# Differential attention rebuilt: sum of the maps on GpSimd, weighing on two column halves, keys by heads, normalising by tokens

## The chip, the cores and the metric

The kernel runs on one core of one Trainium2 chip. The metric is the device time of one execution in microseconds. The kernel before takes 4533.56 us (median of 3 runs, 4523.8 to 4535.81).

## The reference

Two layers of a hybrid block: modulated layer norm, one input projection, three mixers side by side (gated linear attention, differential attention, sliding window attention), output projection, SwiGLU. 256 context tokens and 1024 latent ones, model width 1024. The change touches the differential attention alone: 4 heads, each with two maps of width 32 and values of width 64. Context queries see the 256 context keys, latent queries all 1280.

```python
def diff_attend(q, k, v, lam):
    s = jnp.einsum('bhctd,bhcmd->bhctm', q, k).astype(F32) * (DIFF_DH ** -0.5)
    p = jax.nn.softmax(s, axis=-1)
    w = p[:, :, 0] - lam * p[:, :, 1]
    return jnp.einsum('bhtm,bhmv->bhtv', w.astype(v.dtype), v)

def diff_output(o, g, lam_init):
    on = rms_norm(o, g) * (1.0 - lam_init)      # over the 64 values of a head
```

`lam` is exp(lq1·lk1) - exp(lq2·lk2) + lam_init, one number per layer.

## The kernel before

The program is a chain of blocks, each with its own instruction list for every engine, closed off against the next. `differential_attention` (L1596) runs once per layer, after the gated linear attention and before the sliding window attention. In the second layer it leaves the context queries out.

The work is cut into units: one head of one tile of 128 queries. A pair of tiles is 8 units (`UN`), and there are 4 latent pairs (32 units) in each layer and one context pair in the first. `staggered` (L96) writes the steps of a pair out: in step r every engine does, in a fixed order, its part of several units that are some steps apart (`live(lag)` is true where unit r - lag exists). Each engine's queue is strictly in this order; semaphores tie the engines together.

One unit passes through these operations (before):

- TensorE, L1723: the scores of map 0 and of map 1, into `SC[:, c]` (three banks each). A map's product waits for the exponential of the same map of the unit before.
- VectorE, L1852 and L1854: the maximum over the keys, and its negation.
- ScalarE, L1777: the exponential with the sum of its outputs (`den`).
- one step later VectorE, L1859 and L1861: the reciprocals of both sums, and one of them times -lambda; GpSimd, L1828: map 0 times its reciprocal; VectorE, L1867: map 1 times its factor, plus that: the weights `W`, 128 queries by 1280 keys.
- two steps later TensorE, L1710: ten transposes of `W` in three groups (3, 4, 3 tiles) through the two banks of `TR`; groups 0 and 2 share bank 0. ScalarE, L1785, copies each group to `WT`.
- three steps later TensorE, L1747: the weighing, ten products of V (64 columns stationary) with `WT` (128 columns moving), accumulated in `TR[:, 1]` on the partitions of this head; VectorE, L1872, copies the result to `oT`.

In fp32 a product shows as two matmul rows, a transpose as one.

The order of a step before, per engine. TensorE: scores of map 0 and 1 of unit r, groups 0, 1 and 2 of r-2, weighing of r-3. ScalarE: copy groups 0 and 1 of r-2, exponential 0 of r, copy group 2 of r-2, exponential 1 of r. VectorE: maximum 0 of r, reciprocals of r-1, maximum 1 of r, weights of r-1, output of r-3. GpSimd: its multiplication of r-1.

Ahead of the steps, all keys come in three DMAs (L1680) on SyncE, followed by the queries; GpSimd issues V, lambda's vectors, the norm's gain and the block mean. TensorE waits for these constants (L1697), turns V, and waits for all keys; VectorE computes lambda meanwhile. Behind the steps, the result is normalised head by head over the partitions: squares, a product with the block mean, square root, reciprocal over all columns, and one product (L1802 to L1880).

## Time and profile before

| | |
|---|---|
| median of 3 runs | 4533.56 us |
| the profiled execution | 4548.76 us |
| its span, first to last instruction | 4547.0 us |
| mean granted TensorE clock | 0.888 |
| PE / PEld busy | 3797.9 us (84%) / 3078.6 us (68%) |
| DVE, ACT, POOL busy | 1820.1, 1305.8, 1246.8 us |
| ten-transposes-and-weighing lines, L1710 and L1747 | 104.0 and 164.4 us busy |
| maxima, L1852, and exponentials, L1777 | 196.8 and 171.0 us busy |

Busy times are sums over the span. A busy PE says that matmul rows lie there, not that the array is at its peak. A granted clock of 1.00 is 2.4 GHz, 0.50 is 1.2 GHz. The differential attention lies between 783.5 and 1052 us and between 3149 and 3386 us of the span.

### The profile page before, as it was taken

The numbers are of one execution on the slowest core, as the hardware profiler recorded it, in microseconds if no ns is written. First come the engines' busy times: TensorE is split into PE (matmuls) and PEld (weight loads), VectorE is DVE, ScalarE is ACT, GpSimd is POOL, SyncE is SP. The second block draws the span as 40 slices with busy tenths as digits, with TensorE's granted clock in tenths as the row PEclk, the third lists the DMA queues.
The fourth block names the chain that finished last, engine by engine and source line by source line (L and its number), as shares of the span: only waits on it lengthen the run. The fifth ranks groups of instructions, "written<-read, shape, count | busy, mean of one in ns | idle before, by whom it ended". The sixth has DMA issues, their size and how long they took to land. (4 is left out here: it accounts for less than half of the span.)

```text
span 4547.0 us, 54135 instructions
## 1 busy us (share of the span) xinstructions
PE 3797.9 (84%) x20674; PEld 3078.6 (68%) x20674; DVE 1820.1 (40%) x2680; ACT 1305.8 (29%) x2275; POOL 1246.8 (27%) x877
## 2 busy tenths in 40 slices
PE   7899597795776999999976798696968669999992
PEld 1588487573655888888861687585747548888881
DVE  1104453696754121121228005543968552122215
ACT  2211332574633101111004211332747441111111
POOL 1211321121334323223223211321213243333332
PEclk9999676797988999999998899676989889999996
DMA  7423211203142111111115223202022321111112
GB/s 255 159 83 114 82 24 35 50 11 87 37 137 86 40 33 42 42 37 37 37 58 206 93 80 122 71 13 67 18 58 45 114 83 47 51 46 50 47 37 88
DMA packets 150767, 320.53 MB, mean 70 GB/s; under 512 B 11745, under 2 KB 72033, under 8 KB 150625
## 3 DMA queue, kind: packets, MB, share of 16 engines
q1 hardware_dynamic: 127944, 260.47, 18.4%
q10 hardware_dynamic: 18456, 44.07, 2.6%
q0 software_dynamic: 4224, 14.09, 1.1%
q8 instruction: 90, 1.47, 0.1%
q14 instruction: 53, 0.43, 0.0%
HBM read 250.20 MB, written 68.39 MB: 70 GB/s over the span
## 5 line engine op out<-in xcount | busy, mean ns | idle before, releaser
L1980 POOL TENSOR_TENSOR ffn_wlo<-ffn_raw,ffn_whi 128x1024 fp32r<-128x1024 f32 x132 | 314.6, 2390 | 800.6 <-ACT ffn_whi L1951 800.6
L2044 DVE TENSOR_TENSOR ffn_hid<-ffn_up,ffn_silu 128x512 f32<-128x512 f32 (+1 forms) x110 | 70.2, 638 | 1049.4 <-PE ffn_up L127 1023.2
L1951 ACT CAST ffn_whi<-ffn_raw 128x1024 fp32r<-128x1024 f32 x132 | 136.4, 1049 | 944.7 <-PE ffn_acc L127 467.4
L2049 DVE TENSOR_TENSOR y<-ffn_acc,y 128x512 f32<-128x512 f32 x396 | 274.0, 692 | 266.6 <-PE ffn_acc L127 266.6
L125 PE MATMUL ffn_gate<-second_uhi,ffn_whi 128*128 128x512 f32 (+1 forms) x880 | 326.2, 371 | 37.3 <-POOL ffn_wlo L1980 37.3
L126 PE MATMUL ffn_gate<-second_ulo,ffn_whi 128*128 128x512 f32 (+1 forms) x880 | 325.9, 370 | 0.0
L127 PE MATMUL ffn_gate<-second_uhi,ffn_wlo 128*128 128x512 f32 (+1 forms) x880 | 325.6, 370 | 0.0
L126 PE MATMUL ffn_up<-second_ulo,ffn_whi 128*128 128x512 f32 (+1 forms) x880 | 324.2, 368 | 0.0
L125 PE MATMUL ffn_up<-second_uhi,ffn_whi 128*128 128x512 f32 (+1 forms) x880 | 324.1, 368 | 0.0
L127 PE MATMUL ffn_up<-second_uhi,ffn_wlo 128*128 128x512 f32 (+1 forms) x880 | 324.0, 368 | 0.0
L125 PE MATMUL ffn_acc<-ffn_whi,ffn_hhi 128*128 128x512 f32 x792 | 308.5, 390 | 0.0
L126 PE MATMUL ffn_acc<-ffn_wlo,ffn_hhi 128*128 128x512 f32 x792 | 308.5, 389 | 0.0
L127 PE MATMUL ffn_acc<-ffn_whi,ffn_hlo 128*128 128x512 f32 x792 | 308.4, 389 | 0.0
L611 POOL TENSOR_TENSOR in_wlo<-in_raw,in_whi 128x1024 fp32r<-128x1024 f32 x42 | 100.3, 2390 | 475.5 <-ACT in_whi L635 475.5
L125 PEld LDWEIGHTS ffn_gate<-second_uhi,ffn_whi 128*128 128x128 f32 x880 | 167.1, 190 | 66.4 <-POOL ffn_wlo L1980 38.1
L1011 PE MATMUL gla_unit<-gla_X 64*128 64x64 f32 x1120 | 209.1, 365 | 0.0
L1010 PE MATMUL gla_unit<-gla_X 64*128 64x64 f32 x1120 | 209.1, 365 | 0.0
L1010 PEld LDWEIGHTS gla_unit<-gla_X 64*128 64x128 f32 x1120 | 200.7, 277 | 7.7 <-DVE gla_A L1265 2.7
L1852 DVE TENSOR_REDUCE diff_mx<-diff_scores 128x1 f32<-128x1280 f32 (+1 forms) x144 | 196.8, 1367 | 11.5 <-PE diff_scores L1723 10.3
L1011 PEld LDWEIGHTS gla_unit<-gla_X 64*128 64x128 f32 x1120 | 200.7, 277 | 0.0
L685 DVE LOAD_MASK_SELECT in_swap<-in_stage x18 | 0.3, 14 | 497.9 <-ACT in_stage L640 497.9
L125 PE MATMUL in_acc<-second_uhi,in_whi 128*128 128x512 f32 (+1 forms) x504 | 179.9, 357 | 20.9 <-POOL in_wlo L611 20.9
(269 smaller groups left out, 9172.0 us busy)
## 6 DMA issues: line engine op xcount, KB each, us to landing
ffn_raw<-w_ffn_dram SPq DMA_DIRECT2D x132, 512.0 KB, 3.5
in_raw<-w_in_dram SPq DMA_DIRECT2D x42, 512.0 KB, 3.5
norm_input_ada_w<-w_ada_dram SPq DMA_DIRECT2D x10, 2048.0 KB, 8.1
norm_ffn_ada_w<-w_ada_dram SPq DMA_DIRECT2D x8, 2048.0 KB, 8.8
proj_scratch<-in_stage ACTq DMA_DIRECT2D x24, 640.0 KB, 2.9
ada_w<-w_ada_dram SPq DMA_DIRECT2D x6, 2048.0 KB
heads_scratch<-in_shi ACTq DMA_DIRECT2D x18, 640.0 KB, 3.0
heads_scratch<-in_slo ACTq DMA_DIRECT2D x18, 640.0 KB, 4.2
```

Of the source, the lines that this page charges most:

```text
L125: pe.matmul(out, st_hi, mv_hi, start=start, stop=False)
L126: pe.matmul(out, st_hi, mv_lo, start=False, stop=False)
L127: return pe.matmul(out, st_lo, mv_hi, start=False, stop=stop)
L611: pool.tensor_tensor(wlo[:, s, :, :], raw[:, s, :].rearrange("p (k n) -> p k n", k=KT), whi[:, s, :, :].bitcast(F32), ALU.subtract).then_i ...
L685: dve.stream_shuffle(swap[:, s, :], x, MASK).then_inc(swapped, 1)
L1010: pe.matmul(fslot(s, c), x[UP, :], halves(x, m)[UP, :, 1, :], start=True, stop=True)
L1011: mm = pe.matmul(bslot(s, c), x[DOWN, :], halves(x, m)[DOWN, :, 0, :], start=True, stop=True)
L1852: dve.reduce_max(mx[:, c:c + 1], SC[:, c, 0:keys], AX.X).then_inc(max_done, 1)
L1951: act.copy(whi[:, j % 3, :], raw[:, j % 3, :]).then_inc(w_hi, 1)
L1980: pool.tensor_tensor(wlo[:, j % 3, :], raw[:, j % 3, :], whi[:, j % 3, :].bitcast(F32), ALU.subtract).then_inc(w_ready, 1)
L2044: dve.tensor_tensor(hf[:, c, 0:tn], UP[:, c, 0:tn], sg[:, c, 0:tn], ALU.mult).then_inc(mul_done, 1)
L2049: dve.tensor_tensor(Y[:, tt, cols], ACC[:, half, :], Y[:, tt, cols], ALU.add).then_inc(y_added, 1)
```

## The change

The order of the steps, the split of the work and the start and end of the stage change; what comes out is the same.

- The weights are no longer normalised by queries: W = E0 + ratio·E1 with ratio = -lambda·den0/den1, both operations on GpSimd. The factor 1/den0 is left out, since the RMS norm removes it; epsilon is multiplied by den0 squared instead. `W` has four buffers, and `den` keeps every sum.
- Group 0 of the turned weights is copied by VectorE, groups 1 and 2 by ScalarE.
- The weighing goes on two column halves: the first five key tiles into partitions 0 to 63, the other five into 64 to 127, in turn; VectorE copies one half and adds the other.
- The order of a step is new, and the lags are TURN = 2, REST = 3, WEIGH = 4.
- SyncE loads the first queries, and then the keys head by head (12 DMAs, a semaphore per head); ScalarE issues V. V is turned and lambda computed inside the first step.
- The norm goes by tokens: means with the squares stationary (2 columns moving), root and reciprocal of 20 numbers per partition, and a product with the identity that spreads them.

The core of the diff, by engine (L numbers are those of before):

```diff
 TensorE (L1713)
+            def score(i, r, c):
+                wait_count(pe, exp_done, 2 * (done(i, r) - 1) + c - 1)
+                ... mm = pe.matmul(SC[:, c, a:a + n], ...)
             def step(i, r, live):
                 if live(0):
-                    for c in range(2): ... scores of both maps ...
-                if live(2):
-                    u = r - 2
+                    score(i, r, 0)
+                if live(REST) and not is_ctx(i):
+                    u = r - REST
+                    pe.wait_ge(copied[0], done(i, u))
+                    turn(i, u, 2)
+                if live(WEIGH):
+                    u, h = r - WEIGH, (r - WEIGH) % H
+                    pe.wait_ge(copied[1], done(i, u) + (1 if live(REST) else 0))
+                    pe.wait_ge(copied[0], done(i, u))
+                    wait_count(pe, o_done, done(i, u) - 1)
+                    if not is_ctx(i):
+                        pe.wait_ge(copied[2], third(i, u))
+                    n = (groups(i)[-1][0] + groups(i)[-1][1]) // 2
+                    for c in range(n):
+                        for half in range(2):
+                            k = half * n + c
+                            mm = pe.matmul(TR[64 * half:64 * half + 64, 1, 0:P], V[:, k, 64 * h:64 * h + 64],
+                                           WT[:, u % 2, k * P:(k + 1) * P], start=(c == 0), stop=(c == n - 1))
+                if live(0):
+                    score(i, r, 1)
+                    if first_step(i, r):
+                        values()
+                if live(TURN):
+                    u = r - TURN
                     pe.wait_ge(w_done, done(i, u))
                     wait_count(pe, copied[0], done(i, u) - 1)
                     if not is_ctx(i):
                         wait_count(pe, copied[2], third(i, u) - 1)
                     turn(i, u, 0)
+                    wait_count(pe, copied[1], done(i, u) - 1)
                     wait_count(pe, o_done, done(i, u) - (1 if live.starts and u == 0 else 2))
                     turn(i, u, 1)
-                    if not is_ctx(i):
-                        pe.wait_ge(copied[0], done(i, u))
-                        turn(i, u, 2)
-                if live(3): ... weighing of r - 3 ...
 ScalarE (L1770)
-                if live(2):
-                    take(r - 2, 0)
-                    take(r - 2, 1)
                 if live(0):
                     exponentials(0)
-                if live(2) and not is_ctx(i):
-                    take(r - 2, 2)
+                if live(REST):
+                    take(r - REST, 1)
                 if live(0):
                     exponentials(1)
+                if live(REST) and not is_ctx(i):
+                    take(r - REST, 2)
+                if first_step(i, r): ... exponential of lambda, six copies of V ...
 GpSimd (L1817)
+                    w = W[:, u % 4, 0:keys]
+                    pool.tensor_scalar(w, E[:, u % 2, 1, 0:keys], ratio[:, u % 2:u % 2 + 1], 1.0, ALU.mult, ALU.mult)
+                    pool.wait_ge(w1_done, done(i, u))
+                    pool.tensor_tensor(w, w, E[:, u % 2, 0, 0:keys], ALU.add)
 VectorE (L1846)
+                if live(0):
+                    maximum(i, r, 0)
+                if live(1): ... reciprocal of den1, ratio of r - 1 ...
+                if live(REST):
+                    u = r - REST
+                    dve.wait_ge(turned[0], done(i, u))
+                    wait_count(dve, pv_done, done(i, u) - 2)
+                    dve.tensor_copy(WT[:, u % 2, a * P:(a + n) * P], TR[:, 0, 0:n * P])
+                if live(0):
+                    maximum(i, r, 1)
+                    if first_step(i, r):
+                        difference()
+                if live(WEIGH):
+                    dve.wait_ge(pv_done, done(i, u))
+                    dve.tensor_copy(oT[rows, h // 2, at], TR[rows, 1, 0:P])
+                    dve.wait_ge(half_done, done(i, u))
+                    dve.tensor_tensor(oT[rows, h // 2, at], oT[rows, h // 2, at], TR[other, 1, 0:P], ALU.add)
 the norm (L1753, L1802, L1875)
+                for c in tiles:
+                    mm = pe.matmul(TR[:, i, 2 * c:2 * c + 2], E[:, 0, i, c * P:(c + 1) * P], block_mean[:, 0:P:64], ...)
+                for c in tiles:
+                    for half in range(2):
+                        mm = pe.matmul(SC[64 * half:64 * half + 64, i, c * P:(c + 1) * P], rs[:, i, c, half:half + 1].to_broadcast([P, 64]), ident[:, :], ...)
```

`copied[g]` counts the copies of group g, `third(i, u)` the latent units up to u; `difference` is the chain for lambda, which waits for all constants, and `values` the turning of V, which waits for V.

## Rows read from the trace of the kernel before

**Rows 1.** Windows: from:to, length, busy time of each engine, granted clock, DMA share, GB/s

```profile
783.50:811.20 27.70, 4.96 (x20) 3.71 (x20) 0.58 (x4) 2.96 (x7) 3.04 (x6) 0.50 1.01 222
811.20:838.50 27.30, 20.00 (x64) 12.59 (x64) 16.54 (x65) 13.52 (x50) 3.82 (x8) 0.50 0.11 30
838.50:860.00 21.50, 15.44 (x46) 10.79 (x45) 17.08 (x26) 10.90 (x18) 4.00 (x3) 0.50 0.04 11
860.00:1010.00 150.00, 145.91 (x1005) 119.62 (x1005) 142.99 (x219) 112.72 (x195) 35.95 (x27) 0.99 0.05 15
...
1025.10:1052.40 27.30, 4.56 (x12) 2.20 (x12) 19.32 (x4) 6.37 (x5) 0.00 (x0) 0.71 0.12 48
...
3200.00:3363.10 163.10, 157.17 (x1102) 128.89 (x1100) 148.38 (x231) 117.72 (x205) 38.61 (x29) 1.00 0.05 13
```

**Rows 2.** Timeline of DVE, latent units: start, duration, instruction, idle time before

```profile
901.69 1.49 DVE L1852 TENSOR_REDUCE diff_mx<-diff_scores 128x1 f32<-128x1280 f32 x1
...
912.65 1.49 DVE L1852 TENSOR_REDUCE diff_mx<-diff_scores 128x1 f32<-128x1280 f32 x1
```

**Rows 3.** Timeline of PE, latent units at full clock

```profile
902.14 1.61 PE L1710 MATMUL diff_tr<-ident,diff_w 128*128 128x128 f32 x10
903.74 2.40 PE L1747 MATMUL diff_tr<-diff_wT,diff_V 128*64 128x128 f32 x20
906.07 1.56 PE L1723 MATMUL diff_scores<-diff_k,diff_q 96*128 96x512 f32 x6
```

**Rows 4.** Groups of instructions, whole span: count, busy us, mean ns, idle before

```profile
L1867 DVE SCALAR_TENSOR_TENSOR diff_w<-diff_e,diff_r,diff_w 128x1280 f32<-128x1280 f32 x64 | 99.3, 1552 | 3.0 <-POOL diff_w L1828 2.6 <-issue 0.3
L1828 POOL TENSOR_SCALAR diff_w<-diff_e,diff_rden 128x1280 f32<-128x1280 f32 x64 | 85.2, 1332 | 298.0 <-DVE diff_rden L1859 290.2 <-PE diff_tr L1710 4.2 <-issue 3.6
L910 POOL TENSOR_TENSOR gla_XAB<-gla_E,gla_kq 128x1280 f32<-128x1280 f32 x8 | 23.3, 2909 | 0.6
L1872 DVE COPY diff_oT<-diff_tr 64x128 f32 x48 | 13.7, 285 | 0.8
```

**Rows 5.** Timeline, end of the gated linear attention: mean by tokens, spreading

```profile
769.57 3.89 PE L1048 MATMUL gla_unit<-gla_block_mean,gla_z 128*128 128x2 f32 x20 [2.71 <-ACT gla_z L1157]
...
774.24 3.71 PE L1057 MATMUL gla_unit<-ident,gla_rs 128*64 128x128 f32 x40 [0.77 <-DVE gla_rs L1276]
```

**Rows 6.** Window over the spreading, columns as in the first group

```profile
774.00:778.00 4.00, 3.71 (x40) 3.50 (x40) 0.10 (x2) 0.00 (x0) 0.00 (x0) 0.63 0.00 0
```

**Rows 7.** Timeline of all engines, start of the latent units at half clock

```profile
843.18 1.44 PE L1723 MATMUL diff_scores<-diff_k,diff_q 96*128 96x512 f32 x3 [2.15 <-ACT diff_e L1777]
...
844.65 1.49 DVE L1852 TENSOR_REDUCE diff_mx<-diff_scores 128x1 f32<-128x1280 f32 x1 [1.39 <-PE diff_scores L1723]
...
846.37 1.33 ACT L1777 ACTIVATE diff_e<-diff_scores,diff_negmax 128x1280 f32<-128x1280 f32 x1 [1.65 <-DVE diff_negmax L1854]
...
857.38 2.14 PEld L1710 LDWEIGHTS diff_tr<-ident,diff_w 128*128 128x128 f32 x10
...
859.32 0.58 ACT L1785 COPY diff_wT<-diff_tr 128x512 f32<-128x512 f32 x1 [0.38 <-PE diff_tr L1710]
...
859.80 1.33 ACT L1777 ACTIVATE diff_e<-diff_scores,diff_negmax 128x1280 f32<-128x1280 f32 x1
...
859.96 3.52 PE L1747 MATMUL diff_tr<-diff_wT,diff_V 128*64 128x128 f32 x20
...
861.12 0.48 ACT L1785 COPY diff_wT<-diff_tr 128x384 f32<-128x384 f32 x1
```

**Rows 8.** Timeline: first score product, last output, tail of the first layer

```profile
811.21 0.80 PE L1723 MATMUL diff_scores<-diff_k,diff_q 96*128 96x256 f32 x2 [0.46 <-ACT diff_V L1765]
...
1024.77 0.29 DVE L1872 COPY diff_oT<-diff_tr 64x128 f32<-64x128 f32 x1 [2.51 <-PE diff_tr L1747]
...
1039.89 8.15 DVE L1878 RECIPROCAL diff_e<-diff_e 128x1280 f32<-128x1280 f32 x1
1048.07 1.55 DVE L1880 SCALAR_TENSOR_TENSOR diff_oT<-diff_oT,diff_g,diff_e 128x1280 f32<-128x1280 f32 x1
```

More of the change, by code:

```diff
@@ L1685, in body @@
                         sp.wait_ge(scores, 2 * (done(i, s * H + H - 1) - UN))
-                    for j, part in enumerate((0, 0, 1)):
-                        sp.dma_start(qs[32 * j:32 * j + 32, s, :, :].bitcast(F32),
-                                     heads[part, HEAD_DQ:HEAD_DQ + 2 * P, bass.ds(i * 2 * P + s * P, P)].rearrange("(a p) n -> p a n", p=32)).then_inc(q_in[s], 16)
+                    queries(i, s)
+                    if first and s == 0:
+                        for h in range(H):
+                            keys(h)
             peeled(sp, first_pair, end_pair, body)
@@ L1713, in step @@
+            def score(i, r, c):
+                h = r % H
+                wait_count(pe, exp_done, 2 * (done(i, r) - 1) + c - 1)
+                for a, n in KEYCH[:1 if is_ctx(i) else 3]:
+                    n = min(n, N_CTX) if is_ctx(i) else n
+                    mm = pe.matmul(SC[:, c, a:a + n], qs[:, r // H, 2 * h + c, :], ks[:, 2 * h + c, a:a + n], start=True, stop=True)
+                mm.then_inc(scores, 1)
             def step(i, r, live):
                 if live(0):
-                    s, h = r // H, r % H
@@ L1716, in step @@
-                    if h == 0:
-                        pe.wait_ge(q_in[s], (i - first_pair) * 48 + 48)
-                    for c in range(2):
-                        wait_count(pe, exp_done, 2 * (done(i, r) - 1) + c - 1)
-                        for a, n in KEYCH[:1 if is_ctx(i) else 3]:
-                            n = min(n, N_CTX) if is_ctx(i) else n
-                            mm = pe.matmul(SC[:, c, a:a + n], qs[:, s, 2 * h + c, :], ks[:, 2 * h + c, a:a + n], start=True, stop=True)
-                        mm.then_inc(scores, 1)
@@ L1759, in _ @@
                 mm.then_inc(mean_done, 1)
+            for i in range(2):
+                pe.wait_ge(inv_done, i + 1)
+                for c in tiles:
+                    for half in range(2):
+                        mm = pe.matmul(SC[64 * half:64 * half + 64, i, c * P:(c + 1) * P], rs[:, i, c, half:half + 1].to_broadcast([P, 64]), ident[:, :], start=True, stop=True)
+                mm.then_inc(spread_done, 1)
         @block.scalar
         def _(act):
[L1763 to L1765 removed]
@@ new lines, in maximum @@
+            def maximum(i, r, c):
+                keys = (CTX_TILES if is_ctx(i) else TILES) * P
+                n = 2 * (done(i, r) - 1) + c + 1
+                dve.wait_ge(scores, n)
+                dve.reduce_max(mx[:, c:c + 1], SC[:, c, 0:keys], AX.X).then_inc(max_done, 1)
+                dve.wait_ge(max_done, n)
+                dve.tensor_scalar(ng[:, c:c + 1], mx[:, c:c + 1], -scale, None, ALU.mult).then_inc(neg_done, 1)
+            def step(i, r, live):
+                if live(0):
+                    maximum(i, r, 0)
@@ new lines, in _ @@
+            dve.tensor_tensor(dsq[:, seen, :], den[:, 0, seen, :], den[:, 0, seen, :], ALU.mult).then_inc(dsq_done, 1)
+            dve.wait_ge(dsq_done, 1)
+            for i in range(2):
+                dve.wait_ge(mean_done, i + 1)
+                dve.scalar_tensor_tensor(ms[:, i, seen, :], dsq[:, seen, 2 * i:2 * i + 2], EPS,
+                                         TR[:, i, 2 * tiles[0]:2 * TILES].rearrange("p (c a) -> p c a", a=2), ALU.mult, ALU.add).then_inc(ms_done, 1)
+            for i in range(2):
+                dve.wait_ge(rms_done, i + 1)
+                dve.reciprocal(rs[:, i, seen, :], ms[:, i, seen, :]).then_inc(inv_done, 1)
```

192 lines of the change are left out of this document (95 added, 97 removed).

## The prediction

> **What bounds the kernel now.** I read the windows first, then the groups of instructions, then the order of single instructions. The differential attention is the only stage that the diff touches, and it runs twice, once per layer. The windows [rows 1] cut it into a start that waits for DMAs (27.7 us in the first layer, TensorE does nothing but 5 us of turning V), the context units (27.3 us, first layer only), 32 latent units (838.5 us, where their first score starts, to 1025.1 us: 186.6 us), and a tail of 27.3 us with its store, in which VectorE alone is long busy. The second layer has the same 32 units and the same picture (3200.0 to 3363.1 us). In the middle of the latent units (860 to 1010 us) PE is busy 145.9 of 150 us and DVE 143.0: two engines are nearly full, and neither waits long. The timeline of DVE [rows 2] says which paces: the maximum of map 0 starts at 901.69 us and, two units on, at 912.65 us, so a unit takes 5.48 us, and no idle time stands before these rows. PE's own round is hardly shorter [rows 3]: 1.60 us of turns (902.14 to 903.74 us), 2.33 us of weighing (to 906.07 us) and the six score products of 1.4 us. What matters most for this change is what keeps it so short: S0 and S1 (the two score products) stand one behind the other in PE's queue, and ScalarE takes two of the three turned groups ahead of the exponentials of a step. No engine waits for something that the same step has yet to make, except over one short hop.
>
> **The change, part by part.**
>
> 1. *Work per unit.* VectorE loses the 1.55 us scalar_tensor_tensor [rows 4] and gets a copy of 128x384 out of PSUM (not in the trace; below: the 0.29 us of a 64x128 copy [rows 4], above: the 1.49 us of a read of 1280 columns [rows 2]; ScalarE's own 128x384 copy takes 0.48 us [rows 7], and I take that) and an addition of 64x128 (0.3 us, as the copy beside it). 5.48 - 1.55 + 0.48 + 0.3 is 4.7 us. GpSimd has 1.33 us (its multiplication) plus an addition of 128x1280, which the trace shows in another stage at 2.91 us [rows 4]: 4.24 us, beside everything else. PE's weighing, 2.33 us warm (903.74 to 906.07 us, [rows 3]), runs on two column halves. The one place with such pairs in the trace, 40 instructions of 128 columns into alternating halves [rows 5], took 3.71 us at a mean granted clock of 0.63 [rows 6]. One behind the other, 40 x 128 columns x 2 cycles at 0.63 of 2.4 GHz would be 6.8 us; so the pairing is worth 1.83. Twenty such instructions are 3.71 / 2 = 1.86 us, at clock 0.50 1.86 x 0.63 / 0.50 = 2.3 us, at 1.00 1.2 us. Bounds: no overlap at all (4.6 and 2.3 us) and perfect overlap (2.1 and 1.1 us). The Trainium skill (TensorE: Matmul & The Clock Gate, Measured speedup vs the span model) gives packed column tiles a span of one product plus some 4 ns per tile, that is perfect overlap: by it the 2.3 us would be 2.1 us and the whole forecast about 11 us lower; the trace's 1.83 is nearer to that than to none.
>
> By these sums alone every unit would get shorter. The order of the waits says otherwise.
>
> 2. *The order inside a step.* In the new PE program a step r is S0(r), third group of turns of r-3, weighing of r-4, S1(r), first and second group of turns of r-2. ScalarE's is exponential 0, take group 1 of r-3, exponential 1, take group 2 of r-3. Two waits tie these together. The weighing waits for `copied[1]` of unit r-3, the copy that ScalarE makes behind exponential 0 of step r. The turns of r-2 wait for `copied[2]` of unit r-3 (third(r-2)-1), which ScalarE makes behind exponential 1 of step r. Behind the weighing stands S1(r), which exponential 1 needs; behind the turns stands S0(r+1). So there is one ring through the whole step, with nothing beside it:
> S0 to the start of maximum 0: 1.47 us cold (843.18 to 844.65 us); 1280 columns take 1.07 us at 1.2 GHz and half of it at 2.4, so 0.94 warm;
> maximum and negation to the start of exponential 0: 1.72 us (844.65 to 846.37);
> exponential to the next copy of ScalarE: 1.32 us (859.80 to 861.12);
> copy of 512 to the start of the weighing: 0.64 us (859.32 to 859.96);
> weighing: 2.3 us cold, 1.2 warm (part 1);
> S1 to maximum 1: 1.47 or 0.94; to exponential 1: 1.72; to the last copy: 1.32;
> copy of 384 to the next turn on PE: the 0.64 us less the 0.10 by which this copy is shorter (0.58 and 0.48 us), so 0.54 us;
> seven turns: ten take 2.14 us cold (the weight loads of 857.38 us), so 1.5; ten take 1.60 us warm (902.14 to 903.74 us), so 1.1 [rows 3, 7].
> The sum is 14.0 us cold and 11.4 us warm, against 5.48. The ratio, the copy of group 0 on VectorE and the third group of turns lie beside exponential 0 and the copy of 512 (0.95 + 0.64 against 1.32 + 0.64 us) and cost nothing; VectorE's two output operations lie beside exponential 1; GpSimd's 4.24 us has the whole step.
>
> 3. *Which clock.* PE would do 1.07 + 0.64 + 2.3 + 1.07 + 1.5 = 6.6 us of work in 14.0, 47%, with a wait of over 3 us in each half of the step. The rows show the granted clock at 0.50 (1.2 GHz) through the context units, where PE was busy 20.0 of 27.3 us, and through the start of the latent ones, 15.4 of 21.5 us; it rose to 2.4 GHz only when turns and weighing ran on without a gap around 860 us [rows 1, 7]. The new ring is emptier than either. Both layers enter the stage at 0.50. I take cold.
>
> 4. *The latent units as a whole.* Steps 0 to 2 are bound as now, by exponential to score (838.5 and 843.18 us [rows 1, 7]: 4.7 us a step, 14 us). Step 3 has no weighing, so S1 is not behind exponential 0: 11 us. Steps 4 to 31: 28 x 14.0 = 392 us. Then 2 us of turns that I counted in the last step go, and the drain follows: GpSimd's two operations, four weighings (9.2 us), two units' turns (4.3 us) and about 4 us of hops, 17.5 us with half of GpSimd's time hidden. 14 + 11 + 392 - 2 + 17.5 = 432.5 us, against 186.5: **+246 us per layer, +492 us**.
>
> 5. *Context units.* Their ring has no third group; it closes over weighing, S1, maximum 1, the two output operations on VectorE and the second turn: about 0.6 + 0.7 + 0.4 + 0.3 + 0.5 + 0.6 + 0.6 + 0.6 + 0.3 = 4.6 us (each term the latent one with 256 columns for 1280) instead of about 2.7 (27.3 us less some 6 of drain, over 8 units [rows 1]), in four full steps, and the drain is one step longer: +13 us.
>
> 6. *Start.* Queries and the first head's keys come first. Before, 222 GB/s landed over 27.7 us, 6.1 MB [rows 1], and the first score started at 811.21 us, 27.7 after the first issue [rows 8]. 0.39 MB of queries, 0.98 MB of keys and as much of V beside them are 2.4 MB, 11 us, and S0 can start some 13 us after the issue. But step 0 also holds the lambda chain on VectorE, which waits for the constants, and V's turns on PE (5.0 us busy [rows 1]), whose copies stand behind exponential 1 and lambda on ScalarE; and the last head's keys land as late as before. I take 7 us in the first layer and 8 in the second; the bounds are 0 and 14 each. With part 5 the first layer's start and context units cost +6, the second's start gives -8.
>
> 7. *Tail.* Two reciprocals of 8.15 us and the square roots over 1280 columns go [rows 8]; in their place come mean and spreading by tokens, which the other attention of this kernel already does: 3.9 us for the mean of 128 rows, 3.7 for the spreading [rows 5]. From the last output: squares 1.3 (as an exponential of 1280 columns), means 2 x 3.9, root and reciprocal 0.6, spreading 2 x 3.8, last product 1.5: 18.8 us against 24.6 (1025.06 to 1049.62 us), -6; with the 8 tiles of the second layer -5. Together **-11 us**. The squares and roots are short, so nothing hides here; bounds 0 and -16.
>
> Sum: 492 + 6 - 8 - 11 = +479 us on the profiled execution's 4548.76, that is 5028. The median of the runs is 15.2 lower than that execution, so I forecast 4533.56 + 479 = 5013, say **5010 us**.
>
> **The rivals.**
>
> *The ring runs warm* (13%). If the runs of turns plus S0 (2.6 us cold) and of third group, weighing plus S1 keep TensorE at 2.4 GHz, each full step is 11.4 us: 2 x 28 x 2.6 = 146 us less, with the drain 155: 4855 us. For it: part of the latent start had the same gaps, and the clock did rise in the end. Against it: it rose only behind some 6 us without a gap (857.38 to 863.48 us), and 72 to 73% busy had not raised it [rows 1, 7].
>
> *The halves do not overlap* (6%): weighing costs 4.6 us cold, 60 x 2.3 = 138 us more: 5150 us. Against it speak the pairs of [rows 5], though none of them accumulates.
>
> *No ring: the slowest engine paces* (8%), the one on the other side. It takes the step from part 1: VectorE at 4.7 us, GpSimd at 4.24. 64 x (4.7 - 5.48) = -50, start about -20, tail -11: 4533.56 - 81, about 4455 us. It holds if the copies of unit r-3 are made ahead of the exponentials of the same step, that is if I read one of the two waits a step too late; it decides as soon as the ring is below 4.7 us. A ring in between (only one of the two waits binds, some 7 to 8 us a unit) would give about 4650 us; 3%.
>
> **How the numbers follow.** Forecast 70%, warm 13%, no overlap 6%, no ring 8%, in between 3%. The range takes in the first three with their bounds, 4840 to 5160 us. About 0.3% (14 us) is what a measurement of this kernel can tell from no change. Faster 0.08, same 0.02, slower 0.90.
>
> **What would show it.** The start of maximum 0 from unit to unit: 14 us (11.4 warm, under 5 without the ring). The waits list: weighing waits for the copy of 512 by ScalarE, turns wait for the copy of 384 by ScalarE, both over 2 us a unit, and VectorE waits for scores twice a unit. The clock in the middle of the latent units: 0.50. GpSimd's addition at 2.9 us; the weighing's 20 instructions at 2.3 us. A tail under 20 us. I am wrong if ScalarE's copy of 512 starts before exponential 0 of its step, or if PE is over 80% busy in the middle of the stage.

## The result, and the profile after

The changed kernel takes 4987.7 us (median of 4 runs, 4980.51 to 4995.18), where the kernel before took 4534.69 us beside it: 1.1001 times as long, with an interval of 1.0973 to 1.1029, 453 us more. The profiled execution is the one of 4995.18 us, 446.4 us over the profiled one of before. The forecast was 5010 us.

The loss lies in the latent units, in both layers; the rest of the stage gains a little. The windows of the kernel after, columns as in [rows 1]: the latent units of the first layer but their first steps, their second part, the tail, and the latent units of the second layer.

```profile
841.30:1000.00 158.70, 83.40 (x396) 61.92 (x394) 60.99 (x115) 47.51 (x76) 54.87 (x26) 0.61 0.03 8
1000.00:1262.00 262.00, 138.48 (x758) 105.30 (x758) 88.70 (x177) 70.70 (x118) 80.17 (x38) 0.64 0.02 5
1262.00:1281.00 19.00, 15.44 (x120) 15.14 (x120) 4.09 (x7) 4.13 (x5) 0.00 (x0) 0.64 0.08 35
3385.90:3811.70 425.80, 224.45 (x1172) 170.16 (x1172) 149.88 (x294) 121.13 (x199) 135.09 (x64) 0.63 0.05 12
```

Where PE was busy 97% and DVE 95% of the middle of the stage [rows 1], they are now busy 53% and 38% (83.40 and 60.99 of 158.70 us), and no engine is near full. The clock in this stretch is 0.61 to 0.64, neither the 0.99 of before nor the 0.50 that I took. 186.6 us of latent units have become 420.6 (841.31 to 1261.95 us) and 425.8.

One unit of it, from the timeline of all engines (start, duration, instruction, idle time before and who ended it); the rows answer to [rows 2, 3, 7]. S0 and S1 are the score products of map 0 and map 1:

```profile
1002.92 1.42 PE L1727 MATMUL diff_scores<-diff_k,diff_q 96*128 96x512 f32 x3
1004.37 1.49 DVE L1872 TENSOR_REDUCE diff_mx<-diff_scores 128x1 f32<-128x1280 f32 x1 [4.18 <-PE diff_scores L1727]
...
1006.17 1.33 ACT L1797 ACTIVATE diff_e<-diff_scores,diff_negmax 128x1280 f32<-128x1280 f32 x1 [4.72 <-DVE diff_negmax L1874]
...
1006.45 0.55 DVE L1892 COPY diff_wT<-diff_tr 128x384 f32<-128x384 f32 x1
...
1007.06 0.90 PE L1709 MATMUL diff_tr<-ident,diff_w 128*128 128x128 f32 x3 [2.73 <-DVE diff_wT L1892]
...
1007.49 0.57 ACT L1805 COPY diff_wT<-diff_tr 128x512 f32<-128x512 f32 x1
...
1008.12 2.40 PE L1753 MATMUL diff_tr<-diff_wT,diff_V 128*64 128x128 f32 x20 [0.16 <-ACT diff_wT L1805]
1008.16 2.89 POOL L1850 TENSOR_TENSOR diff_w<-diff_w,diff_e 128x1280 f32<-128x1280 f32 x1
...
1010.45 1.00 PE L1727 MATMUL diff_scores<-diff_k,diff_q 96*128 96x512 f32 x3
1011.49 1.49 DVE L1872 TENSOR_REDUCE diff_mx<-diff_scores 128x1 f32<-128x1280 f32 x1 [4.49 <-PE diff_scores L1727]
...
1013.30 1.33 ACT L1797 ACTIVATE diff_e<-diff_scores,diff_negmax 128x1280 f32<-128x1280 f32 x1 [5.23 <-DVE diff_negmax L1874]
...
1014.62 0.47 ACT L1805 COPY diff_wT<-diff_tr 128x384 f32<-128x384 f32 x1
...
1015.23 1.73 PE L1709 MATMUL diff_tr<-ident,diff_w 128*128 128x128 f32 x7 [3.77 <-ACT diff_wT L1805]
...
1016.61 1.42 PE L1727 MATMUL diff_scores<-diff_k,diff_q 96*128 96x512 f32 x3
1018.06 1.49 DVE L1872 TENSOR_REDUCE diff_mx<-diff_scores 128x1 f32<-128x1280 f32 x1 [4.32 <-PE diff_scores L1727]
```

It can be read as one chain: S0, maximum 0, exponential 0, the copy of 512, the weighing, S1 (1010.45), maximum 1, exponential 1, the copy of 384, the turns (1015.23), S0 of the next step, and its maximum at 1018.06 us, 13.69 us behind the last one. Before, it was 5.48 us for the two units of [rows 2]; over all steady latent units (from the seventh on, both layers) the mean before is 5.35, and after 13.66. VectorE stood idle for 4.2 to 4.5 us before each maximum, PE 3.77 us before the turns. A second branch, over VectorE's copy of group 0 and the third group of turns, is nearly as long: it ends at 1007.96 us, the copy of 512 at 1008.06. The list of waits between 900 and 1200 us (sum, times, longest) names the same hand-overs (the longest of the lines left out, GpSimd waiting for the factor, lies off this chain):

```profile
ACT diff_e L1797 <- DVE diff_negmax L1874: 219.6, 44, 5.4
...
DVE diff_mx L1872 <- PE diff_scores L1727: 191.4, 44, 4.7
PE diff_tr L1709 <- ACT diff_wT L1805: 81.4, 22, 3.8
```

### The profile page after: what moved, and what is told of

Read it like the earlier page. It is cut to its first block and busy times, and to the rows that moved or that the text cites. A ratio compares the mean times of both kernels' runs of the same rounds, so it can differ in the third digit from the quotient of the medians.

```text
span 4993.2 us, 55029 instructions
## 1 busy us (share of the span) xinstructions
PE 3899.1 (78%) x20870; PEld 3141.5 (63%) x20870; DVE 1761.2 (35%) x2758; ACT 1275.3 (26%) x2203; POOL 1435.6 (29%) x945
## 5 line engine op out<-in xcount | busy, mean ns | idle before, releaser
L1709 PE MATMUL diff_tr<-ident,diff_w 128*128 128x128 f32 x656 | 171.9, 423 | 382.0 <-ACT diff_wT L1805 216.3
L1709 PEld LDWEIGHTS diff_tr<-ident,diff_w 128*128 128x128 f32 x656 | 119.0, 215 | 436.2 <-DVE diff_wT L1892 188.5
L1797 ACT ACTIVATE diff_e<-diff_scores,diff_negmax 128x1280 f32<-128x1280 f32 (+1 forms) x144 | 177.4, 1232 | 631.1 <-DVE diff_negmax L1874 628.0
L1848 POOL TENSOR_SCALAR diff_w<-diff_e,diff_ratio 128x1280 f32<-128x1280 f32 (+1 forms) x72 | 89.0, 1237 | 606.4 <-DVE diff_ratio L1886 517.3
L1727 PE MATMUL diff_scores<-diff_k,diff_q 96*128 96x512 f32 (+1 forms) x400 | 161.5, 525 | 53.9 <-DMA diff_k<-heads_scratch 45.7
L1011 PE MATMUL gla_unit<-gla_X 64*128 64x64 f32 x1120 | 199.6, 353 | 0.0
```

What stands on the lines that cost most here:

```text
L1011: mm = pe.matmul(bslot(s, c), x[DOWN, :], halves(x, m)[DOWN, :, 0, :], start=True, stop=True)
L1709: mm = pe.transpose(TR[:, g % 2, c * P:(c + 1) * P], W[:, u % 4, (a + c) * P:(a + c + 1) * P], ident[:, :])
L1727: mm = pe.matmul(SC[:, c, a:a + n], qs[:, r // H, 2 * h + c, :], ks[:, 2 * h + c, a:a + n], start=True, stop=True)
L1797: act.activation(E[:, r % 2, c, 0:keys], SC[:, c, 0:keys], ACT.Exp, bias=ng[:, c:c + 1], scale=scale, accum_out=den[:, c, tile_of(i, r), r ...
```

## The experiments

They are in the order in which they ran. "Unit" is the distance from one maximum of map 0 to the next; in the kernel before it is 5.35 us on the mean. Each ratio is taken against runs of the kernel before made beside that kernel. The diffs are shortened, and an order of steps is given in words.

**1. Copies ahead.** In the kernel after, ScalarE takes each of its two groups ahead of the exponential that stood before it, not behind.

```diff
-exponentials(0); take(r - REST, 1); exponentials(1); take(r - REST, 2)
+take(r - REST, 1); exponentials(0); take(r - REST, 2); exponentials(1)
```

> The changed kernel with one thing swapped on ScalarE: group 1 of unit r-3 is taken ahead of exponential 0 of step r, and group 2 ahead of exponential 1. TensorE's order stays. Ring theory: both waits that the prediction named are met early, but the ring does not open, it goes through its next arm: VectorE's copy of group 0 stands behind maximum 0 and the ratio (2.08 us from maximum 0 to that copy, then 0.6 to the third turns), so the weighing gets only some 0.3 us earlier; the second half closes over maximum 1, the two output operations and the second turn (1.04 + 1.65 + 0.6 + 0.9 us instead of 6.2), 1.9 us earlier. Unit 13.7 - 2.2 = 11.5 us, total about 4850 us. Rival, that these two waits were the whole ring: the unit falls to what the fullest engine needs, 4.7 us, total about 4420 us.

4862.19 us, ratio 1.0711 (1.0686 to 1.0735); a unit takes 11.4 us on the mean (10.8 to 12.1) at clock 0.62. Two of the links (exponential to copy) are out of the chain, and 2.3 us of 13.7 are gone. In the first half little is won, as expected, because the branch over VectorE takes over: the weighing starts 4.9 us behind S0 (1003.80 to 1008.73 us) instead of 5.2.

**2. Scores together as well.** On top of 1, S1 stands directly behind S0 in PE's queue, ahead of the third group and the weighing.

```diff
                     score(i, r, 0)
+                    score(i, r, 1)
...
-                    score(i, r, 1)
```

> As the kernel with the takes ahead, and S1 of unit r follows S0 at once on TensorE, ahead of the third turns and the weighing. Ring theory: VectorE no longer waits in mid-step for a score behind the weighing; what is left goes over maximum 0, ratio, copy of group 0, maximum 1, output operations, second turn, S0: about 2.1 + 0.6 + 1.65 + 0.65 + 0.7 + 0.95 = 6.7 to 7.5 us a unit, total about 4560 to 4610 us. Rival, that the lost time is GpSimd's addition or a slower weighing and not the order: nearly nothing changes against the kernel with the takes ahead.

4631.8 us, ratio 1.0203 (1.0179 to 1.0227): 230 us less, close above the range expected. The unit is not steady: while the weighing is at full clock (1.31 us a piece) units are 6.65 us apart, while it is at half clock (2.40 us) mostly 8.1 to 8.8. I had forecast the order of the waits, but not that this kernel would change between two clocks in the middle of a stage. The mean unit of the first layer is 7.7 us, so by estimate 1.0 us of it is the clock.

**3. The order of before.** All new parts stay (GpSimd's sum, halves, keys by heads, the norm by tokens), but the steps stand as they did: S0, S1, groups 0, 1 and 2 of r-2, weighing of r-3; ScalarE copies all three groups, two of them ahead of exponential 0, one between the two.

```diff
-TURN, REST, WEIGH = 2, 3, 4
+TURN, REST, WEIGH = 2, 2, 3
 TensorE: score(0), score(1), turns 0 and 1, turn 2, weighing
 ScalarE: take 0, take 1, exponentials(0), take 2, exponentials(1)
```

> All new parts of the change (both sums on GpSimd, weighing on two column halves, four buffers of W, keys by heads, V and lambda in the first step, norm by tokens), but the order and the lags of the kernel before: scores 0 and 1, three groups of turns of r-2, weighing of r-3, ScalarE takes all three groups as before. Ring theory: no ring; a unit costs what its fullest engine needs, GpSimd 4.3 us, TensorE 4.2 to 4.4, VectorE 4.2, ScalarE 4.1, so 4.4 to 4.8 us against 5.48, and the start and the tail gain as in the changed kernel (about 7 and 5 us a layer): 4450 to 4470 us, faster than the kernel before by 1.5%. Rival, that the new parts themselves cost time (GpSimd's two operations of 4.2 us in series delay W, and the exponential waits for E): 5.5 us or more a unit, total at or above 4510 us.

4504.0 us, ratio 0.9925 (0.9907 to 0.9942), the lowest median of this study (the interval of kernel 10 overlaps with it). It lies between what the theory (4450 to 4470) and the rival (4510 or more) said; the unit is nearer to the rival's. The window over the middle of its stage (columns as in [rows 1]), then its timeline:

```profile
860.00:1000.00 140.00, 113.11 (x931) 80.38 (x931) 102.59 (x200) 103.10 (x181) 110.38 (x52) 0.99 0.05 15
```

```profile
906.83 0.84 PE L1727 MATMUL diff_scores<-diff_k,diff_q 96*128 96x512 f32 x3 [0.84 <-ACT diff_e L1797]
...
908.30 0.97 ACT L1805 COPY diff_wT<-diff_tr 128x384 f32<-128x384 f32 x2 [1.52 <-PE diff_tr L1709]
...
909.15 1.35 ACT L1797 ACTIVATE diff_e<-diff_scores,diff_negmax 128x1280 f32<-128x1280 f32 x1
...
910.47 0.49 ACT L1805 COPY diff_wT<-diff_tr 128x384 f32<-128x384 f32 x1
...
910.82 1.36 ACT L1797 ACTIVATE diff_e<-diff_scores,diff_negmax 128x1280 f32<-128x1280 f32 x1
...
912.33 0.50 PE L1727 MATMUL diff_scores<-diff_k,diff_q 96*128 96x512 f32 x1 [0.84 <-ACT diff_e L1797]
```

So the order is worth 484 us (4987.7 to 4504.0), more than the whole loss; the new parts together gain some 30. (With the order the copy of group 0 goes back from VectorE to ScalarE, so the edit is not of the order alone.) But the latent units of the first layer take 186.6 us, as before, and a unit 5.37 us on the mean, not 4.7, no less than the 5.35 of the kernel before: S1 waits 0.84 us for exponential 1 of the unit before, and from one S1 to the next (turns, two copies, exponential 0, third copy, exponential 1: 906.83 to 912.33 us) the chain is 5.5 us. The gain lies at the ends: from the stage's first DMA issue to the end of the norm's last product on VectorE it takes 250.6 us in the first layer (266.1 before) and 222.9 in the second (234.4).

**4. Gaps filled.** In the kernel after, TensorE multiplies in its two gaps (7 and 9 products of 128x256 into score banks that are free) and throws the results away: the ring is the same, the clock is not.

```diff
+            def fill(i, r, c, n):
+                pe.wait_ge(exp_done, 2 * done(i, r) - 1 - c)
+                for _ in range(n):
+                    pe.matmul(SC[:, c, 0:256], ident[:, :], vT[:, 0, 0:256], start=True, stop=True)
...
+                        fill(i, r, 1, 7)     # ahead of the third group
+                    fill(i, r, 0, 9)         # ahead of groups 0 and 1
```

> The changed kernel, its order untouched, with products that nobody reads added on TensorE in the two gaps of each full step: 7 of 128x256 fp32 behind S0 and 9 behind S1, into score banks that are free then. The output is unchanged. Question: the clock. Ring theory with the warm prices: TensorE is always busy, the granted clock is 1.00, S0, S1, weighing and turns shrink to 0.94, 0.94, 1.24 and 1.1 us, and the unit falls from 13.7 to 11.6 us; total 4987 - 56 x 2.1 = about 4870 us. Rival, that the clock hardly matters to a ring made of waits: 13.7 us stay, or it gets slower because the fillers (3.0 and 3.9 us warm, twice that cold) stand in the way.

4854.44 us, ratio 1.0694 (1.0668 to 1.0719).

```profile
900.00:1100.00 200.00, 191.71 (x1210) 161.80 (x1205) 84.11 (x162) 65.56 (x107) 74.42 (x36) 1.00 0.04 10
```

PE is busy 192 of 200 us, the clock is 1.00, and a unit takes 11.2 us on the mean instead of 13.7. So the clock's share of the loss is 133 us, and the ring at full clock, fillers included, is the other 320. Useless work makes this kernel faster.

**5. Turns between the scores.** Kernel 3 with S1 behind the first two groups of turns instead of ahead of them.

```diff
 score(i, r, 0)
-score(i, r, 1)
 turn(i, r - 2, 0); turn(i, r - 2, 1)
+score(i, r, 1)
```

> The kernel with all new parts in the old order, and one move on TensorE: groups 0 and 1 of the turns of r-2 stand between S0 and S1 of unit r, not behind both. Theory from that kernel's trace: its 5.35 us a unit are again a ring, a short one: exponential 1 of r-1, S1 of r, first turns (0.7 us behind S1's start), the two copies of ScalarE (0.53 and 0.92 us), exponential 0, copy of group 2, exponential 1. With the turns ahead of S1 the copies no longer wait for exponential 1 of the unit before, and the unit costs what the fullest engine needs, GpSimd's 4.3 us: 4.5 to 4.8 us, total 4450 to 4470 us. Rival, that GpSimd's two operations in series pace it already (they are busy 4.3 of 5.35 us, then wait for the ratio): 5.3 us stay, 4504 us.

A miss: 4576.22 us, ratio 1.0087 (1.0056 to 1.0118), 72 us slower than kernel 3. The timeline shows what I had not counted:

```profile
908.77 1.75 PE L1709 MATMUL diff_tr<-ident,diff_w 128*128 128x128 f32 x7 [2.66 <-POOL diff_w L1851]
...
915.41 1.49 DVE L1873 TENSOR_REDUCE diff_mx<-diff_scores 128x1 f32<-128x1280 f32 x1
...
917.36 0.22 DVE L1887 SCALAR_TENSOR_TENSOR diff_ratio<-diff_den,diff_nlam,diff_rden 128x1 f32<-128x1 f32 x1
...
917.78 1.33 POOL L1849 TENSOR_SCALAR diff_w<-diff_e,diff_ratio 128x1280 f32<-128x1280 f32 x1 [4.60 <-DVE diff_ratio L1887]
...
919.20 2.88 POOL L1851 TENSOR_TENSOR diff_w<-diff_w,diff_e 128x1280 f32<-128x1280 f32 x1
...
922.13 1.75 PE L1709 MATMUL diff_tr<-ident,diff_w 128*128 128x128 f32 x7 [2.60 <-POOL diff_w L1851]
...
923.54 1.41 PE L1727 MATMUL diff_scores<-diff_k,diff_q 96*128 96x512 f32 x3
```

The turns wait 2.6 us for GpSimd, and S1 is queued behind them. GpSimd was late because the factor it multiplies by (L1887) came late, and that stands on VectorE behind maximum 0 of the next unit, 915.41 us. Two units take 13.36 us.

But the late factor does not do this by itself. The same kernel, with the factor as late, made its first units in 5.1 to 5.4 us each (maxima of map 0 from 849.7 to 881.5 us), with the granted clock at 1.00 from 855 to 875 us; the turns waited 1.2 to 1.5 us for GpSimd there. The clock fell at about 883 us, and from there on the units are long and short in turn. The second layer shows the same, some units later. The windows (columns as in [rows 1]):

```profile
850.00:870.00 20.00, 16.09 (x141) 13.02 (x140) 15.56 (x30) 15.38 (x28) 14.80 (x8) 0.92 0.07 20
870.00:890.00 20.00, 15.45 (x123) 12.57 (x124) 14.55 (x28) 14.87 (x26) 14.82 (x7) 0.91 0.08 21
890.00:910.00 20.00, 13.88 (x104) 11.39 (x103) 13.27 (x28) 11.89 (x20) 13.79 (x7) 0.77 0.08 21
```

**6. Only the sum on GpSimd.** The kernel before with both operations on `W` on GpSimd and four buffers, with the factor in the form that this needs (epsilon is not scaled).

```diff
+pool.tensor_scalar(w, E[:, u % 2, 1, 0:keys], r1[:, u % 2:u % 2 + 1], 1.0, ALU.mult, ALU.mult)
+pool.tensor_tensor(w, w, E[:, u % 2, 0, 0:keys], ALU.add)
-dve.scalar_tensor_tensor(W[:, b, 0:keys], E[:, b, 1, 0:keys], r1[:, b:b + 1], W[:, b, 0:keys], ALU.mult, ALU.add)
```

> The kernel before with one part of the change: both operations of the weights on GpSimd (map 1 times the ratio, plus map 0), four buffers of W, and nothing else. Epsilon of the norm is not scaled with the sum of exponentials here, which leaves the last digits of the output a little different. VectorE falls from 5.48 to some 3.9 us of work a unit, but TensorE still needs 5.33 us with its weighing on one column half, and the short ring over S1, turns, copies and exponentials takes 5.35 us. Theory: 5.35 us a unit, about 8 us less in all, 4526 us, hard to tell from no change. Rival, that VectorE alone bounded the kernel before: 64 x 1 us less, 4470 us. Rival, that GpSimd's addition is the harm: over 4545 us.

Also a miss: 4560.37 us, ratio 1.0062 (1.0039 to 1.0084), although VectorE lost 1.55 us of work a unit. The unit takes 5.77 us where the kernel before takes 5.35.

**7. Only the norm by tokens.** The kernel before with the new tail (the part "the norm" of the diff; epsilon is added as before, without the scaling by den0 squared).

> The kernel before with one other part: the norm at the end of the stage by tokens (means with the squares stationary, root and reciprocal of 20 numbers per partition, spreading by a product). Theory from the changed kernel's trace: 24.6 us of tail become 19.0 in the first layer and 20.1 become 15.1 in the second, 10.7 us less in all: 4524 us, ratio 0.9976. Rival, that the small products cost as much as the reciprocals: no change.

4519.15 us, ratio 0.9961 (0.9942 to 0.998), 19 us less than the kernel before beside it; the forecast was 11.

**8. One column half.** The kernel after with the weighing of before.

```diff
-mm = pe.matmul(TR[64 * half:64 * half + 64, 1, 0:P], V[:, k, 64 * h:64 * h + 64], WT[:, u % 2, k * P:(k + 1) * P], ...)
+mm = pe.matmul(TR[64 * (h % 2):64 * (h % 2) + 64, 1, 0:P], V[:, c, 64 * h:64 * h + 64], WT[:, u % 2, c * P:(c + 1) * P], ...)
```

> The changed kernel with one edit: the weighing goes as in the kernel before, its ten key tiles (20 matmul rows) all on one column half, and VectorE copies the result without the addition. In the kernel after, the weighing stands in the ring between the copy of the last turned group and the scores of map 1, and the ring is never hidden, so the whole difference comes out in the time. Theory (two halves overlap, worth about half of the rows' time): the weighing takes some 4.2 us at the clock of that stretch instead of 2.33, VectorE saves 0.3 us outside the ring, a latent unit takes 15.5 us instead of 13.7, and the time is 4988 + 64 x 1.85 = about 5105 us. Rival (the halves do not overlap, and the pairs only look shorter): 13.7 us per unit, 4980 to 4990 us. Rival (longer rows keep TensorE busier and the granted clock rises over 0.61): between, near 5050 us.

5055.32 us, ratio 1.1158 (1.111 to 1.1205), 68 us over the kernel after: neither the 117 us of the theory nor nothing.

```profile
1000.55 3.75 PE L1751 MATMUL diff_tr<-diff_wT,diff_V 128*64 128x128 f32 x20 [0.16 <-ACT diff_wT L1803]
...
1004.22 0.84 PE L1727 MATMUL diff_scores<-diff_k,diff_q 96*128 96x512 f32 x3
...
1015.42 4.53 PE L1751 MATMUL diff_tr<-diff_wT,diff_V 128*64 128x128 f32 x20 [0.15 <-ACT diff_wT L1803]
...
1019.88 1.09 PE L1727 MATMUL diff_scores<-diff_k,diff_q 96*128 96x512 f32 x3
```

Both hold at once. Where the clock stays low (1015.42 to 1019.88 us) the weighing takes 4.46 us against 2.33 on two halves: the pairing is worth a factor of 1.91. But in 10 of the 13 units between 900 and 1100 us it takes 3.6 to 3.8 us, between the two levels, so the clock rises within it, and the scores behind it run at full clock (0.84 us for three products, 1.00 in the kernel after). The third reading, between and near 5050 us, was right.

**9. Factor first.** Kernel 6, with VectorE's reciprocal and factor ahead of maximum 0.

```diff
-maximum 0 of r; reciprocal and factor of r - 1; maximum 1 of r
+reciprocal and factor of r - 1; maximum 0 of r; maximum 1 of r
```

> The kernel before with both operations on the weights on GpSimd (it took 4560 us, 5.78 us per unit where the kernel before takes 5.48, although VectorE had become idle for a third of the time) and one edit on top: VectorE computes the factor of the unit before ahead of the maximum of map 0, not behind it. Theory (the slow part is a ring over two units: exponential 1, scores and maximum 0 of the next unit, factor, 1.33 + 2.91 us on GpSimd, turns, copies, exponentials): the maximum, 1.49 us, leaves a ring that is 11.55 us for two units, so it falls under TensorE's own 5.4 us per unit, the unit takes 5.4 to 5.5 us, and the time is 4535 to 4545 us. Rival (contention between GpSimd and VectorE or something else in the trace makes it slow): 5.8 us per unit, 4560 us. Rival (the maximum of map 0, now 0.4 us later, delays exponential 0 and takes back what the ring gives): 4560 us or more.

4537.01 us, ratio 1.0011 (0.9993 to 1.0029), and 5.33 us a unit, the pace of the kernel before: the loss of kernel 6 is back, and nothing beyond it. Kernel 6 first, kernel 9 behind it:

```profile
907.07 1.66 PE L1710 MATMUL diff_tr<-ident,diff_w 128*128 128x128 f32 x10 [0.58 <-POOL diff_w L1831]
...
911.94 1.49 DVE L1855 TENSOR_REDUCE diff_mx<-diff_scores 128x1 f32<-128x1280 f32 x1 [0.39 <-PE diff_scores L1723]
...
913.72 0.22 DVE L1865 SCALAR_TENSOR_TENSOR diff_r<-diff_den,diff_nlam,diff_rden 128x1 f32<-128x1 f32 x1
...
914.15 1.33 POOL L1829 TENSOR_SCALAR diff_w<-diff_e,diff_r 128x1280 f32<-128x1280 f32 x1 [1.76 <-DVE diff_r L1865]
...
915.56 2.91 POOL L1831 TENSOR_TENSOR diff_w<-diff_w,diff_e 128x1280 f32<-128x1280 f32 x1
...
918.53 0.66 PE L1710 MATMUL diff_tr<-ident,diff_w 128*128 128x128 f32 x4 [0.50 <-POOL diff_w L1831]
```

```profile
906.46 0.22 DVE L1859 SCALAR_TENSOR_TENSOR diff_r<-diff_den,diff_nlam,diff_rden 128x1 f32<-128x1 f32 x1
906.71 1.49 DVE L1863 TENSOR_REDUCE diff_mx<-diff_scores 128x1 f32<-128x1280 f32 x1
...
906.88 1.33 POOL L1829 TENSOR_SCALAR diff_w<-diff_e,diff_r 128x1280 f32<-128x1280 f32 x1 [1.00 <-DVE diff_r L1859]
...
912.28 1.61 PE L1710 MATMUL diff_tr<-ident,diff_w 128*128 128x128 f32 x10
```

In kernel 6 the factor (913.72) waits for maximum 0, GpSimd starts at 914.15 us, and its 4.3 us end just before the turns of 918.53 us, which had waited for them; from 907.07 us, the turns two units earlier, this is a ring of 11.46 us for two units. In kernel 9 the factor comes ahead of the maximum (906.46 and 906.71 us), and no wait stands before the turns at 912.28 us.

**10. Third copy on VectorE.** Kernel 3, group 2 copied by VectorE behind maximum 1.

```diff
-                    take(r - REST, 2)                      # ScalarE, between the exponentials
+                    dve.tensor_copy(WT[:, u % 2, a * P:(a + n) * P], TR[:, 0, 0:n * P])   # VectorE, behind maximum 1
```

> The fastest kernel so far (the new parts in the order of the kernel before, 4504 us, ratio 0.9925) with one edit: group 2 of the turned weights is copied by VectorE behind the maximum of map 1, and no longer by ScalarE between its two exponentials. In that kernel ScalarE paces the units at 5.4 us: exponential 0 ends at 910.5 us, the copy at 910.8, and exponential 1, whose maximum was ready at 909.9, starts only then; the scores of map 1 of the next unit wait 0.84 us for it. Theory (ScalarE is the bound there): 0.3 us per unit go, 64 units, 4504 - 20 = about 4485 us, ratio 0.988; VectorE has 4.2 us of work in a unit and 4.7 with the copy. Rival (VectorE's copy holds the output of the unit ahead and with it the weighing, or its later maximum 0 becomes the late one): 5.4 us or more, 4504 us or slower.

4512.17 us, ratio 0.995 (0.9922 to 0.9978): the theory's 4485 us is missed, the rival's 4504 us or slower came true; 5.37 us a unit, as in kernel 3. ScalarE was not alone at its bound: units alternate between 5.04 and 5.68 us, and the turns of the longer one wait 0.45 us for GpSimd, the ring of kernel 6 again.

**11. Kernel 5 with the factor first**, the edit of 9.

> The kernel with the turns between the two score products (4576 us; 6.68 us per unit, clock 0.79 in the middle) with one edit: VectorE computes the factor of the unit before ahead of the maximum of map 0. Theory (the same ring over two units as in the sum-alone kernel: exponential 1 ends at 914.9 us, the maximum 0 that stands ahead of the factor runs from 915.4 to 916.9, the factor comes at 917.4, GpSimd's two operations end at 922.1, and the turns, with the scores of map 1 behind them, wait for that; 13.36 us for two units): the factor comes some 2.0 us earlier, two units take 11.2 to 11.4 us, the clock goes back to 1.00, and the time is 4576 - 64 x 1.0 = about 4510 us. Rival (the slow part is that the turned groups wait for their copies, whatever the factor does): 6.5 us or more per unit, 4565 us or more.

4517.32 us, ratio 0.9969 (0.9949 to 0.9989), 5.61 us a unit, clock 0.93 between 860 and 1000 us. The loss of kernel 5 against the kernel before is gone: with the factor early the long and short units do not appear. The gain that was forecast for turns between the scores does not appear either: 5.61 us a unit is more than the 5.37 of kernel 3. So the late factor is needed for the long units, but it is not the whole cause: kernel 5 ran its first units fast with a late factor. That the fall of the clock sets the long units off is read from the order of events, and no run tests it; nor does one show why the clock fell there.

**12. Kernel 10 with the factor first**, the same edit.

> The kernel of the order of before in which VectorE also copies group 2 (4512 us, 5.37 us per unit: it alternates between 5.04 and 5.68, and before the longer one the turns wait 0.45 us for GpSimd) with one edit: VectorE computes the factor of the unit before ahead of the maximum of map 0. Theory (the two-unit ring through GpSimd sets 5.37): that wait goes, but a shorter ring stands behind it, in which VectorE makes factor (0.5 us), maximum 0 and maximum 1 (1.62 us each) one behind the other between two exponentials 1 (1.35 us, and about 0.2 us of hand-overs): 5.3 us per unit, 4505 to 4510 us, hardly a gain. Rival (ScalarE alone is the bound once GpSimd's ring is cut): 5.04 us per unit and 4490 us.

Another miss: 4519.33 us, ratio 0.9969 (0.9941 to 0.9997), and 5.5 us a unit, not 5.3: slower inside than kernel 10 (5.37). The times of the two kernels are not apart beyond their intervals. The ring through VectorE (factor, both maxima, exponential 1) is there, and I had its hand-overs too short: 912.38 us to 917.91 us from one exponential 1 to the next, in which the factor ends 0.9 us behind the exponential. Whoever moves the factor ahead takes 1.5 us out of GpSimd's ring and puts 0.4 to 0.9 us into VectorE's. It pays in 9 and 11 and not here.

## Why the prediction was right, step by step

*The ring (part 2)* is shown: each of its links is in the timeline above, and experiments 1 to 3 take it apart step by step, 126, 230 and 128 us. The clock is in these shares: it was 0.62 in kernel 1, 0.84 in kernel 2 and 0.99 in kernel 3, so an estimate of 60 of the last 128 us (1.0 us in each of some 60 units) is clock and not order. Measured against the sum's terms: S0 to maximum 1.45 us (1.47 forecast), maximum to exponential 1.80 (1.72), exponential to copy 1.32, copy to weighing 0.63 (0.64), weighing 2.33 (2.3), S1 to maximum 1 1.04 (1.47), copy to turns 0.61 (0.54), turns to S0 1.38 (1.5): 13.7 instead of 14.0. Maximum 1 to exponential 1 and on to its copy take what their twins take, 1.81 and 1.32.

*The clock (part 3)* was the step with the mistake. I took 0.50 throughout, and named 0.50 as a sign; the chip granted 0.61 to 0.64 on the mean. Short windows over the unit above show where it moved: 0.50 from 1008.1 to 1010.4 us (the weighing), 0.81 from 1010.4 to 1011.5 (S1), 1.00 from 1011.5 to 1013.5 (TensorE waits), 0.50 again from 1015.2 us (the turns). So S1 is the only term that it changes, 0.43 us too large in the sum (1.47 for 1.04), and the forecast was close because the rest of the work did run at 0.50. I had also read the kernel before a little wrongly: there the clock rose inside the weighing of 859.96 us (granted 0.50 up to 861.5 us, 1.00 from 862.5 on), not behind it at 863.48 us. The price of the clock over the whole step is nearly what I took: 2.6 us forecast (14.0 less 11.4), 2.5 us in experiment 4 (13.7 to 11.2). That the rival of a warm ring (4855 us) meets the 4854 us of the filled kernel to 1 us is luck: the rival took 155 us off 5010, the fillers took 133 off 4988.

*The halves (parts 1, 2).* 2.33 us cold and about 1.25 at full clock, as forecast from [rows 5, 6]; worth 1.91 cold (experiment 8) and 1.83 warm by the rows' durations (2.40 us in [rows 3], 1.31 in the kernels at full clock), where I had 1.83. The rival without overlap falls. By the Trainium skill (TensorE: Matmul & The Clock Gate, Measured speedup vs the span model) an estimate for the ten pairs of rows cold is 10 x 128 columns x 2 cycles at 1.2 GHz, 2.13 us, plus some 4 ns for the second of a pair. The trace has 2.33, near that rule and a little over it.

*VectorE's and GpSimd's work (part 1).* The copy of 384 took 0.55 us (0.48), the addition on GpSimd 2.89 us (2.91). The error of the rival "no ring" is its price: even in the order of before the unit is 5.4 us, not 4.7, since the ring of experiment 3 over ScalarE's copies and exponentials comes next, and the one over GpSimd close to it (experiments 9 to 12). Its starting point was off as well: the 5.48 us of [rows 2] hold the longest of the steady units (5.56), the mean is 5.35. A sum of each engine's work is a floor, not a forecast.

*The latent units (part 4)*: +234 and +239 us against +246 each. Of the 12 us less in the first layer 8 are the 0.3 us a step (the S1 term above all) and 2 the drain of 15.1 us instead of 17.5. The second layer's +239 hold 5 us by which its first unit is late, which part 6 counts under the start; without them it is +234 too.

*Context units and start (parts 5, 6).* A context unit takes 4.7 us (4.6), and the first score product starts 14.8 us behind the first issue (13). From the first issue to the latent units it is 56.1 us in the first layer, 55.0 before: +1.1, forecast +6; the start gained 13 us there (27.7 to 14.8), not 7, and the context units lost 14 (27.3 to 41.4), not 13. In the second layer the scores of the second unit start 25.5 us behind the issue, 32.8 before: -7.3, forecast -8.

*The tail (part 7).* Timeline of DVE in the kernel after, against [rows 8]:

```profile
1261.67 0.28 DVE L1905 TENSOR_TENSOR diff_oT<-diff_oT,diff_tr 64x128 f32<-64x128 f32 x1
...
1267.91 0.17 DVE L1913 SCALAR_TENSOR_TENSOR diff_ms<-diff_dsq,diff_tr 128x20 f32<-128x20 f32 x1 [5.73 <-PE diff_tr L1777]
1272.10 0.18 DVE L1913 SCALAR_TENSOR_TENSOR diff_ms<-diff_dsq,diff_tr 128x20 f32<-128x20 f32 x1 [4.01 <-PE diff_tr L1777]
...
1277.10 1.55 DVE L1921 SCALAR_TENSOR_TENSOR diff_oT<-diff_oT,diff_g,diff_scores 128x1280 f32<-128x1280 f32 x1 [4.26 <-PE diff_scores L1783]
1279.35 1.55 DVE L1921 SCALAR_TENSOR_TENSOR diff_oT<-diff_oT,diff_g,diff_scores 128x1280 f32<-128x1280 f32 x1 [0.70 <-PE diff_scores L1783]
```

The two reciprocals over all columns (8.15 us for the one of [rows 8]) are gone; the tail takes 18.95 us instead of 24.56 (-5.6, forecast -6) and 15.0 instead of 20.1 in the second layer (-5.1, forecast -5). Alone (experiment 7) the norm by tokens gives 19 us, more than forecast, and its trace agrees: from the last output it takes 15.4 us in the first layer and 11.5 in the second, 9.2 and 8.7 less than before. Most of the 3.6 us by which this tail is shorter than that of the changed kernel is the clock: the forty products of the means take 8.66 us there at a granted clock of 0.50 (1263.40 to 1272.06 us) and 5.97 us here, where the first 2.4 us of them ran at 1.00.

Together, with the 5 us counted once, the parts measured give +451 us (234 + 234 + 1 - 7 - 6 - 5), against a forecast of +479 and +446 between the two profiled executions. Of the 28 us too much, 24 are the latent units and 5 the start of the first layer.

## What to carry to other kernels

In an engine's queue the order decides before the amount of work does: for each wait ask what the awaited instruction stands behind on its own engine, and what is queued behind the waiting one, and follow that until it closes; if it closes within one step, add its links, and that is the step's time, if it is longer than the fullest engine's work. Work moved to an idle engine is no gain either if it joins a ring over two units: the factor, 0.2 us of work queued behind a maximum of 1.5 us, held up GpSimd's 4.3 us and with them the turns (experiments 6 and 9). Keep long independent pieces of TensorE's work next to each other: here gaps cost twice, as waiting and as clock (320 and 133 us).

## What was not expected of the hardware

The granted clock is not a state of a stage: with gaps of 2.7 and 3.8 us in a step of 13.7 us it goes up and down inside every step (S0's three products take 1.42 us, S1's, 7.5 us later, 1.00). Experiment 2 shows a loop that holds either level for several units, 6.65 us or 8.1 to 8.8 us apart, and kernel 5 one that alternates, weighings of 1.31 and 2.40 us in turn. And work thrown away (experiment 4) is worth 133 us here, where it fills the gaps.
